# Placing the residual-tile loads two weight panels earlier in the load queue of a decoder layer

**Trace summary.** One profiled execution on the slowest core, in us unless ns is written; L12 is line 12 of the kernel. 1 busy time (PEld: TensorE's weight loads), 2 busy tenths in 40 slices (PEclk: granted clock), 3 DMA queues, 4 the chain that ended last, 5 costly groups with the idle time before them and its releaser, 6 DMA issues. The chain is left out here.

```text
span 3218.8 us, 35837 instructions
## 1 busy us (share of the span) xinstructions
PE 2985.6 (93%) x13972; PEld 2397.5 (74%) x13972; DVE 1480.5 (46%) x2234; ACT 1148.9 (36%) x1840; POOL 1027.5 (32%) x507
## 2 busy tenths in 40 slices
PE   7977999999999999999999999999779999667898
PEld 5866787877887878778888787788668888565742
DVE  5545655665246556652465566524343222313111
ACT  4554454344234543442345434423332222111100
POOL 2210433333434333334343333343224444410000
PEclk8988999999999999999999999999889999656679
DMA  5346532222344232223442222233313332661156
GB/s 146 112 115 141 141 83 86 72 72 85 95 125 141 79 89 70 75 79 98 128 141 82 83 72 73 83 95 117 98 47 97 99 98 85 160 205 50 60 184 224
DMA packets 493181, 336.64 MB, mean 105 GB/s; under 512 B 58703, under 2 KB 458195, under 8 KB 492998
## 3 DMA queue, kind: packets, MB, share of 16 engines
q1 hardware_dynamic: 488510, 327.94, 35.0%
q10 hardware_dynamic: 1880, 6.34, 0.6%
q0 software_dynamic: 2624, 0.09, 0.1%
HBM read 311.96 MB, written 23.33 MB: 104 GB/s over the span
## 5 line engine op out<-in xcount | busy, mean ns | idle before, releaser
L786 POOL TENSOR_TENSOR w_lo<-w_raw,w_hi 128x1024 fp32r<-128x1024 f32 x400 | 974.1, 2438 | 1757.2 <-ACT w_hi L800 1757.2
L1593 PE MATMUL L<-xa_h,w_hi 128*128 128x512 f32 x1536 | 615.1, 400 | 3.9 <-DVE xa_l L1420 3.9
L1595 PE MATMUL L<-xa_l,w_hi 128*128 128x512 f32 x1536 | 603.7, 393 | 0.0
L1594 PE MATMUL L<-xa_h,w_lo 128*128 128x512 f32 x1536 | 603.6, 393 | 0.0
L800 ACT ACTIVATE w_hi<-w_raw 128x1024 fp32r<-128x1024 f32 x400 | 421.3, 1054 | 446.9 <-PE L L1595 421.7
L1593 PEld LDWEIGHTS L<-xa_h,w_hi 128*128 128x128 f32 x1536 | 291.5, 190 | 76.1 <-issue 11.4
L1595 PEld LDWEIGHTS L<-xa_l,w_hi 128*128 128x128 f32 x1536 | 291.0, 189 | 62.0
L1594 PEld LDWEIGHTS L<-xa_h,w_lo 128*128 128x128 f32 x1536 | 291.6, 190 | 59.3 <-issue 1.0
L1552 DVE TENSOR_TENSOR sg<-sg,L 128x512 f32<-128x512 f32 x88 | 60.5, 687 | 521.6 <-PE L L1595 521.6
L1593 PE MATMUL L<-hid_h,w_hi 128*128 128x512 f32 x704 | 280.2, 398 | 6.9 <-DVE hT L1560 6.9
L1594 PE MATMUL L<-hid_h,w_lo 128*128 128x512 f32 x704 | 275.2, 391 | 0.0
(11 more groups left out here) (495 smaller groups left out, 4424.6 us busy)
## 6 DMA issues: line engine op xcount, KB each, us to landing
w_raw<-in_w_gate_dram SPq DMA_DIRECT2D x88, 512.0 KB, 3.8
w_raw<-in_w_up_dram SPq DMA_DIRECT2D x88, 512.0 KB, 3.8
w_raw<-in_w_down_dram SPq DMA_DIRECT2D x88, 512.0 KB, 3.4
w_raw<-in_w_in_dram SPq DMA_DIRECT2D x56, 512.0 KB, 3.8
xt<-xT_dram SPq DMA_DIRECT2D x56, 256.0 KB, 4.2
wS<-in_w_down_dram SPq DMA_DIRECT2D x11, 1024.0 KB, 5.0
wS<-in_w_gate_dram SPq DMA_DIRECT2D x10, 1024.0 KB, 5.1
wS<-in_w_up_dram SPq DMA_DIRECT2D x10, 1024.0 KB, 5.1
```

The source lines that it names most:

```text
L786: pool.tensor_tensor(w_lo[:, n % RING, 0:w], w_raw[:, n % RING, 0:w], w_hi[:, n % RING, 0:w].bitcast(F32), ALU.subtract)\
L1593: pe.matmul(acc, wh, rh, start=(k == 0), stop=False)
L1594: pe.matmul(acc, wl, rh, start=False, stop=False)
L1595: last = pe.matmul(acc, wh, rl, start=False, stop=(k == kn - 1))
```

**Timings so far.**

| what | value |
|---|---|
| time, median of 3 | 3220.6 us (3218.3 to 3224.14) |
| the profiled execution | 3220.6 us, span 3218.8 us |
| TensorE busy (matmul) | 2985.6 us, 93% of the span |
| VectorE busy | 1480.5 us, 46% |
| ScalarE busy | 1148.9 us, 36% |
| GpSimd busy | 1027.5 us, 32% |
| granted TensorE clock, mean | 0.932 |
| DMA, mean | 105 GB/s |

**Task.**

```python
xn = rmsnorm(h, g_mix)
z, xbc, dt_raw, q, k, v = jnp.split(xn @ w_in, SPLITS, axis=-1)
y_ssd, new_conv, new_ssm = ssd_branch(z, xbc, dt_raw, ...)      # state-space heads
y_att, new_k, new_v = swa_banded(q, k, v, sinks, rel_bias)       # sliding-window heads
h = h + jnp.concatenate([y_ssd, y_att], axis=-1) @ w_out
h = h + cross_attention(rmsnorm(h, g_cross), mem_k, mem_v, w_cq, w_co)
hn = rmsnorm(h, g_ffn)
h = h + (jax.nn.silu(hn @ w_gate) * (hn @ w_up)) @ w_down
y = rmsnorm(h, g_final)
```

**Modification.** In blocks 1 to 3 every load of a residual or input tile moves forward in the queue: the first four of a block stand ahead of panel W3 instead of W4, and each later one stands four instead of six panels behind the use of the tile whose buffer it takes. In block 0 nothing changes. Waits, buffers and transfers stay the same.

```diff
         for j, (_, kind, i) in enumerate(use):
             x_tiles.append((kind, b + (kind == "n"), i))
-            x_before.append(w0 + 4 if j < XR else min(w0 + use[j - XR][0] + (4 if b == 0 else 6), NPAN))
+            x_before.append(w0 + (4 if b == 0 else 3) if j < XR else min(w0 + use[j - XR][0] + 4, NPAN))
```

**Effect.** Run time went up by 0.92%.

The kernel became slower: 3248.57 us median (3246.17 to 3255.84), against 3219.6 us for the kernel before in the same series. The ratio is 1.0092, 95% interval 1.0079 to 1.0104: 29 us more, outside the range of the prediction.

The account below looks back on a forecast made before the run. VectorE's chain of additions and scalings was taken to set the end of stage W, by little. About 1 us gained and 0 to 1 us lost in each of two blocks, against 3220.6 us, gave 3221 us, range 3215 to 3229.

Parts of the forecast that it names:

- The earlier loads can remove at most 1.6 us of VectorE's waits: Stage W: VectorE's wait for a tile goes, 0.82 us in block 1 and at most as much in block 2.
- waiting inside the load queue: Blocks 1 and 2: later tiles hold back panels from W7 on; ScalarE loses 0 to 1 us in each block.
- The first four tiles cost nothing: Blocks 1 to 3: first tiles move ahead of W3 at no cost, W4 and W5 being issued from 933.99 on.
- ScalarE loses 0 to 1 us at W7: W7 arrives near 977.5 to 978, rounded before at 977.42; likewise the two panels behind; delay paid once per block.
- In block 3 no delay: Block 3: nothing is scaled ahead, so buffers come free earlier and no delay was expected.
- The strongest way to slower: Tiles and panels land 2 us later; three late panels in two blocks stall TensorE 12 us: 3233 us; chance of slower 0.15.

**Why the prediction was wrong.**

The prediction was 3221 us, no difference; the kernel took 3248.57 us, 29 us more. The main cause is two output stores in the same queue as the tile loads. The change put tile loads that wait for VectorE (for hT, the sums of residual and projection, of tiles 0 and 1) ahead of them. The panels of the output projection are W0 to W7. In block 1 the stores were issued at 963.81 us instead of 954.21; ScalarE, which needs the buffer that a store frees, idled 11.1 us (10.9 and 13.3 in the other blocks), and the squares of hT and the rounding of weight panel W5 behind that wait came 8 us later, of which 1.2 us had been lost before this stage's first sum. TensorE then waited 5.2 us for that panel. With only the stores moved ahead of the waiting tiles, the changed kernel took 3216.22 us, ratio 1.0002 (0.9993 to 1.0011) to the kernel before; with only the stores moved behind such tiles, the kernel before took 3234.9 us, ratio 1.0055 (1.0041 to 1.0069).

Step by step:

- *The earlier loads can remove at most 1.6 us of VectorE's waits.* Right: the waits for a tile, 0.82 us in block 1 and 0.22 us in block 2, are gone, and with the later tiles back at their old distance they are there again (0.61 and 0.24 us).
- *What they add is waiting inside the load queue, priced at 0 to 1 us in each of two blocks for late weight panels.* Waiting inside the queue was right, the list of what waits was not, and this is the step that failed. The sum went through the panels behind the waiting tiles and put nothing for the two output stores that stand in the same queue ahead of W7. They cost 7.0, 8.8 and 9.4 us in the three blocks, 25 us by the shift between VectorE's hT of tiles 0 and 2. The kernel's code has them (ahead of panel `w0 + 7`), and the timeline before shows them at 954.21 between two panels and ScalarE already waiting 2.09 us for one: a consumer without slack.
- *The first four tiles cost nothing, as W4 and W5 are issued long before use.* The time doesn't show a cost, but W4 and W5 were no longer issued early: tiles that wait for VectorE were put ahead of both. W4 was issued at 951.20 us in block 1, where it had been in a burst from 933.99 on, and ScalarE waited 0.87 us for it (1.37 us in block 2).
- *ScalarE loses 0 to 1 us at W7, once per block, and it doesn't add up.* Too small. In block 1 of the changed kernel ScalarE waits 1.44 us for W7, 2.05 us for the next panel and 5.01 us for the one behind it; in block 2 it is 1.51, 1.83 and 1.33 us. With the later tiles back at their old distance the shift no longer rises at the end of the stage and the time is 3242.76 us, so these panels were worth about 3 us, a size that the intervals don't settle.
- *In block 3 no delay.* Wrong: 9.4 us between hT of tile 0 and tile 2, the largest step of the three, for the stores stand there too; and ScalarE waits 2.68 us for W7.
- *The strongest way to slower: bursts land 2 us later and stall TensorE 12 us.* The direction came true, not the reason, as far as the main loss goes: the tiles' median landing fell from 4.2 us to 3.1 us, and the stores were issued late, not slow in flight. At the end of stage W of block 1 the reason did show: the panel that ScalarE waited 5.01 us for was issued at 991.30 us behind stores, tiles and another panel, while the DMA engines were fully busy (shares of 0.94 to 1.12 from 990 to 998 us), and it and the two like it took 7.4 us to land (median) against 3.9 us for such panels before. So a part of the 3 us above can be this.
- *What a stall costs.* The 12 us were idle time alone. In the profiled executions idle time is 24.3 us of the 32.4 us that the span grew; the other 8.1 us are busy time, and a part of them is clock: after the 5.2 us stall in block 1 the granted clock was at its lower level. The changed kernel's windows of TensorE, 971 to 985 us (length, busy and matmuls, granted clock, DMA share, GB/s):

```profile
971.00:974.00 3.00, 0.12 (x1) 1.00 0.00 0
974.00:976.00 2.00, 0.00 (x0) 0.54 0.32 53
976.00:979.00 3.00, 2.65 (x6) 0.50 0.29 75
979.00:982.00 3.00, 3.00 (x10) 0.67 0.29 81
982.00:985.00 3.00, 3.00 (x14) 1.00 0.85 250
```

TensorE had been idle since 971; then the 11 matmuls from 976.35 on took 4.8 us, where 2.5 us are enough at full clock (one starts every 0.23 us from 981.1 on, as in the same stretch of the changed kernel with the stores moved ahead).

The Trainium skill, "DMA: Bandwidth & Descriptors", section "Rules for kernel authors", advises to issue a DMA early, compute, and wait on its semaphore late. The trace agrees for the tile whose wait of 0.82 us went away: its load was issued 0.7 us after the start of the sum that frees its buffer, 4.3 us after it in the kernel before. It also shows the limit: an early place in the queue isn't an early issue when the transfer must wait for a free buffer. The tile moved from ahead of W6 to ahead of W4 was issued at 950.83, 1.25 us later than in the kernel before (949.58) in a timeline that had slipped by 1.2 us: no earlier at all. What moved was everything behind it.

**What to carry to other kernels.**

In a queue that issues in order, a transfer that waits for a buffer should stand where that buffer is about to be free: moved ahead of that point it gained nothing here and delayed all that stood behind it. Before moving one, list everything that it overtakes, the stores too, and for each the engine that waits for it and the slack that this engine has in the timeline. A store is part of a dependency as much as a load, when it frees a buffer that an engine needs before it can go on to the critical work behind.

**What was not expected of the hardware.**

A stall of TensorE cost more than its length. Behind 5.2 us of idle time the granted clock read 0.54, 0.50 and 0.67 in the windows from 974 to 982 us, and 1.00 again from 982; the lower level is 1.2 GHz of 2.4. Eleven matmuls that took 4.8 us instead of 2.5 us are some 2.3 us on top (an estimate from the starts of the matmuls). The stalls at W5 in blocks 2 and 3, 5.49 and 5.46 us, were followed by a granted clock of 0.50 too, and by the same estimate cost 2.0 and 2.3 us more. The second stall of block 1, 5.24 us behind stage W, has a share as well, with a granted clock of 0.74 and 0.54 from 1002 to 1012 us; the kernel before idled 2.72 us at that place and kept 1.00 from 994 to 1000 us. How much of the 8.1 us by which the busy time grew is clock isn't settled: the changed kernel with the two stores moved ahead, and the same with the later tiles back too, are equal in time, and the busy times of their profiled executions lie 7.6 us apart.
